# A decoder block on eight cores: attention in steps of two units, paired scores, projections in pieces

## The chip, the cores and the metric

The kernel runs on one Trainium2 chip, on all 8 cores; each core computes one element of the batch, with no traffic between cores. The metric is the device time of the slowest core, in microseconds.

## What is computed

One decoder block for x of 2048 x 1024 per core: a conditioned SwiGLU FFN, then two token mixers side by side (a chunked retention and a differential attention), merged by gates, then a second FFN and a final norm. The change concerns the differential attention: 8 heads, each with two maps of 64 dimensions for queries and keys and one value of 128 dimensions.

```python
def diff_attention(q, k, v, lam):
    # q, k: (B, H, 2, S, 64); v: (B, H, S, 128)
    slopes = jnp.exp2(-8.0 * (jnp.arange(H) + 1.0) / H)
    bias = -slopes[:, None, None] * dist          # dist = query position - key position
    s = einsum('bhmqd,bhmkd->bhmqk', q, k) * scale + bias[None, :, None]
    s = where(dist >= 0, s, -inf)
    p = softmax(s, axis=-1)
    a = p[:, :, 0] - lam * p[:, :, 1]
    return einsum('bhqk,bhkd->bhqd', a, v)        # then an rmsnorm over the 128 dimensions
```

## The kernel before

The program is written engine by engine: TensorE (`pe_...`), ScalarE (`act_...`), VectorE (`dve_...`), GpSimd (`pool_...`) and SyncE (`sp_...`), each with its own list of instructions in the order of the code, tied together by semaphores. The stages follow one another: start and first FFN, retention (`pe_ret`), attention (`pe_diff`, L1341), merge, second FFN, end. There is no scheduler: the loops and a few tables of numbers set the order.

Attention works on the transposed scores. For a head, the 2048 queries are four blocks of 512 (qb), the keys sixteen tiles of 128 (kt). A unit is one (qb, kt) with kt up to 4 qb + 3, so block 0 has 4 units, block 1 has 8, block 2 12 and block 3 16: NU = 40 units per head (`UNITS`, L1172). The last four units of a block lie on the diagonal; they compute only 512, 384, 256 and 128 columns and add a mask to their first 128 by one more matmul with the identity (L1321).

Per unit, TensorE computes the scores of both maps into one of two pairs of PSUM banks (`pe_diff_scores`, L1308), ScalarE takes the exponential of both at once into one of four buffers d_P (`act_diff`, L1374), and two units later TensorE multiplies by the values (`pe_diff_pv`, L1325): up to eight matmuls of 128 x 129, where column 129 is a column of ones that collects the softmax sum. All accumulators of a block stand in banks 4 to 6. Once the block's last PV is done, VectorE takes reciprocals of the sums and scales the accumulators into d_oall (`dve_diff_epi1`, L1401 and L1403); from then on the first PV of the next block may write the banks (`pe.wait_ge(s.d_oall, ...)` in `pe_diff_pv`). The rest of the epilogue (`dve_diff_epi2`, L1411 to L1424) combines the maps, squares, sums, lets GpSimd compute the power -1/2 (L1233), scales four pieces into d_n, and SyncE transposes them by DMA.

The position term is in the scores' matmul. Map 0 uses partitions 0 to 63 for the head's 64 dimensions and 64 to 69 for six rows of position constants; map 1 uses partitions 64 to 127 for its dimensions and 0 to 5 for the constants, with zeros (cleared by GpSimd, `pool_diff_clear`) between. So d_Q and d_K exist per head parity and per map, and `sp_diff_ali` loads the constants for each head by four small DMAs.

Projections: the q, k and v of the next head are computed by the same TensorE loop. One group gives 128 rows by 512 columns: eight matmuls of 512 columns for q or k (L1294), 32 matmuls of 128 columns for v (L1298). There are 12 groups per head, i = 0 to 7 alternating q and k, 8 to 11 v. While head h runs, group i of head h + 1 stands in unit `PROJ_AT[i]` between the scores and the PV; it goes to bank 7 and VectorE evacuates it (`dve_diff_evac`) before the next group may start. Q and K take two evacuations of 64 partitions each (L1387, L1388, L1390, L1391), V one (L1384). Head 0's groups stand in the last steps of the retention stage (`pe_ret`, `dve_ret`) in banks 0 and 1. The last head has no projections beside it.

The wait that starts a head is for all 12 of its evacuations (`pe.wait_ge(s.d_ev, 12 * (h + 1))`). Weights for head h + 2 are issued by GpSimd's queue at the start of head h, ahead of the four powers of head h (`pool_diff`).

```python
UNITS = [(qb, kt) for qb in range(NB) for kt in range(4 * qb + 4)]
LAG = 2
PROJ_AT = (2, 6, 9, 12, 14, 17, 20, 23, 26, 29, 32, 35)
```

On VectorE, the loop `dve_diff` runs over the same units g: first the evacuation of the group at g, then the rest of the epilogue of a block that ended at g - 1, then the start of the epilogue of a block that ends at g.

## Time and profile before

| | |
|---|---|
| median of 3 runs | 2482.31 us (2480.59 to 2701.81) |
| the profiled execution | 2483.24 us |
| its span on the slowest core (core 5) | 2481.7 us |
| spans of the eight cores | 2470.5 to 2481.7 us |
| mean granted TensorE clock, per core | 0.960 to 0.969 |
| TensorE matmuls busy | 2278.2 us (92%) |
| VectorE busy | 1178.9 us (48%) |
| ScalarE busy | 841.6 us (34%) |
| GpSimd busy | 273.9 us (11%) |

Busy times are sums of recorded durations. Matmuls overlap, so what a matmul costs its successor is read from start to start. The clock is given as a share of 2.4 GHz; 1.0 is that level and 0.5 the 1.2 GHz level, and a mean between the two tells how long the lower level held.

### The profile page before, as it was taken

How to read it: one execution, taken by the hardware profiler on the slowest of the kernel's cores; microseconds unless marked ns; L12 is line 12 of the kernel's file. 1: busy time of each engine (PE TensorE's matmuls, PEld its weight loads, DVE VectorE, ACT ScalarE, POOL GpSimd, SP SyncE). 2: the span in 40 equal slices, each digit the busy share in tenths (PEclk: the TensorE clock that was granted, in tenths of full speed). 3: DMA queues.
4: the chain of work that ended last, by engine and by line, in shares of the span. 5: the costliest groups of instructions: out<-in, count | busy, mean ns of one | idle time of the engine just before them, and what ended most of it. 6: DMA issues, size and time to landing. Idle time of an engine off the chain costs nothing.

```text
span 2481.7 us, 43054 instructions; the slowest of 8 cores (2470.5 to 2481.7 us)
## 1 busy us (share of the span) xinstructions
PE 2278.2 (92%) x15160; PEld 1312.2 (53%) x15160; DVE 1178.9 (48%) x2226; ACT 841.6 (34%) x1315; POOL 273.9 (11%) x288
## 2 busy tenths in 40 slices
PE   4899999999999999789999986999997799999986
PEld 3444444443444444466666665888875344444433
DVE  3433144265656656655555553555556333244255
ACT  4411100154555555355555555111125321100122
POOL 1000000021111111210001102000013100000021
PEclk8899999999999999899999998999998899999988
DMA  9864463731040411313232207786554024230102
GB/s 216 110 85 69 68 92 47 100 35 18 18 69 18 77 27 22 51 30 32 33 33 33 33 20 95 189 184 150 167 149 87 6 34 69 34 52 1 18 23 114
DMA packets 167918, 167.85 MB, mean 68 GB/s; under 512 B 47200, under 2 KB 146528, under 8 KB 163616
## 3 DMA queue, kind: packets, MB, share of 16 engines
q0 software_dynamic: 111136, 85.01, 26.6%
q1 hardware_dynamic: 56576, 80.09, 10.9%
q8 instruction: 130, 2.13, 0.3%
q14 instruction: 76, 0.62, 0.1%
HBM read 225.96 MB, written 19.92 MB: 99 GB/s over the span
## 4 chain that ended last, share of the span: by engine, by line
PE 80%; DVE 8%; issue 3%; ACT 3%; DMA 3%; POOL 2%; DVEq 0%; SPq 0%; POOLq 0%; ACTq 0%
PE psum L616 12%; PE psum L588 12%; PE psum L594 12%; PE psum L930 9%; PE psum L927 4%; PE psum L1335 4%; PE psum L1537 4%; PE psum L1318 4%; PE psum L1549 4%; PE psum L1294 4%; PE psum L1298 2%; PE psum L1527 2%; PE psum L1565 2%; DMA xs<-x 2%; PE psum L993 1%
## 5 line engine op out<-in xcount | busy, mean ns | idle before, releaser
L588 PE MATMUL psum<-hT,wA 128*128 128x512 bf16 x1408 | 340.6, 386 | 24.7 <-ACT sa L648 21.4
L658 DVE TENSOR_TENSOR actb<-psum,sa 128x512 bf16<-128x512 f32 x176 | 121.2, 691 | 497.7 <-PE psum L594 472.3
L1374 ACT ACTIVATE d_P<-psum 128x1024 bf16<-128x1024 f32 (+1 forms) x320 | 276.1, 895 | 209.2 <-PE psum L1318 123.0
L594 PE MATMUL psum<-hT,wA 128*128 128x512 bf16 x1408 | 334.4, 380 | 0.0
L648 ACT ACTIVATE sa<-psum 128x512 bf16<-128x512 f32 x176 | 104.6, 597 | 677.4 <-PE psum L588 677.4
L616 PE MATMUL psum<-actb,wB 128*128 128x512 bf16 x1408 | 319.2, 386 | 2.0 <-DVE actb L658 2.0
L667 DVE SCALAR_TENSOR_TENSOR xT<-psum,gatef,xT 128x512 f32<-128x512 f32 x256 | 191.7, 750 | 127.6 <-PE psum L616 114.0
L588 PEld LDWEIGHTS psum<-hT,wA 128*128 128x128 bf16 x1408 | 138.2, 99 | 195.3 <-issue 37.2
L616 PEld LDWEIGHTS psum<-actb,wB 128*128 128x128 bf16 x1408 | 139.5, 99 | 179.5 <-issue 25.5
L594 PEld LDWEIGHTS psum<-hT,wA 128*128 128x128 bf16 x1408 | 138.5, 98 | 168.7 <-issue 4.7
L1335 PE MATMUL psum<-d_V,d_P 128*128 128x129 bf16 x2176 | 183.1, 226 | 26.0 <-DVE d_oall L1403 25.9
L1318 PE MATMUL psum<-d_Q,d_K 70*128 70x512 bf16 (+7 forms) x640 | 186.8, 362 | 15.1 <-ACT d_P L1374 15.0
L1335 PEld LDWEIGHTS psum<-d_V,d_P 128*128 128x128 bf16 x2176 | 149.9, 101 | 83.0 <-issue 38.7
L1107 DVE SCALAR_TENSOR_TENSOR r_R<-r_R,psum 128x512 f32<-128x512 f32 x120 | 82.0, 683 | 121.6 <-PE psum L993 121.5
L1604 ACT ACTIVATE m_s<-psum 128x256 f32<-128x256 f32 x128 | 47.9, 385 | 265.5 <-PE psum L1537 265.5
L1294 PE MATMUL psum<-hT,wB 128*128 128x512 bf16 x512 | 123.4, 386 | 13.6 <-DVE d_K L1388 10.5
L930 PE MATMUL psum<-wA,hT 128*128 128x512 bf16 x512 | 122.6, 383 | 4.2 <-ACT r_v L1011 4.2
L1549 PE MATMUL psum<-m_gin,wA 128*128 128x256 bf16 x1024 | 122.2, 273 | 0.6 <-DMA m_gin<-ret_sp 0.5
L927 PE MATMUL psum<-hT,wA 128*128 128x512 bf16 x512 | 120.9, 379 | 0.0
L1549 PEld LDWEIGHTS psum<-m_gin,wA 128*128 128x128 bf16 x1024 | 100.0, 98 | 12.7 <-issue 1.1
L1622 DVE SCALAR_TENSOR_TENSOR xT<-psum,gatef,xT 128x256 f32<-128x256 f32 x256 | 102.7, 474 | 0.0
L897 POOL TENSOR_TENSOR r_mv<-r_mv,nhalf 128x1 f32<-128x1 f32 x64 | 47.3, 739 | 397.2 <-DVE r_mv L1122 397.2
(154 smaller groups left out, 2851.5 us busy)
## 6 DMA issues: line engine op xcount, KB each, us to landing
m_gin<-ret_sp SPq DMA_DIRECT2D x32, 1024.0 KB, 7.2
wA<-w_ffn_in POOLq DMA_DIRECT2D x20, 1024.0 KB, 17.0
wC<-w_cond POOLq DMA_DIRECT2D x14, 1024.0 KB, 11.3
m_din<-diff_sp SPq DMA_DIRECT2D x32, 384.0 KB, 4.9
wB<-w_ffn_out POOLq DMA_DIRECT2D x10, 1024.0 KB, 13.7
xs<-x SPq DMA_DIRECT2D x16, 512.0 KB, 11.6
ret_sp<-r_gst SPq DMA_DIRECT2D x32, 256.0 KB, 3.3
out<-ost SPq DMA_DIRECT2D x16, 512.0 KB, 2.7
```

Of the source, the lines that this page charges most:

```text
L588: a = pe.matmul(pa[:, :], lhsT=wa[:, kc, ft * 128:(ft + 1) * 128], rhs=t.hT[:, kc, tsl(tb)], start=kc == 0, stop=kc == KC - 1)
L594: b = pe.matmul(pb[:, :], lhsT=wb[:, kc, ft * 128:(ft + 1) * 128], rhs=t.hT[:, kc, tsl(tb)], start=kc == 0, stop=kc == KC - 1)
L616: o = pe.matmul(po[:, :], lhsT=wo[:, ft, dc * 128:(dc + 1) * 128], rhs=t.actb[q % 2][:, ft, tsl(tb)], start=(q, ft) == terms[0], stop=(q, ...
L658: dve.tensor_tensor(out=t.actb[c % 2][:, ft, tsl(tb)], in0=t.ps[2 + n % 2][:, :], in1=t.sa[n % 2][:, :], op=ALU.mult).then_inc(s.f_act[i], 1)
L667: dve.scalar_tensor_tensor(out=t.xT[:, dc, tsl(tb)], in0=t.ps[OUT_BANK[m]][:, :], scalar=t.gatef[:, i * 8 + dc:i * 8 + dc + 1], in1=t.xT[: ...
L927: i = pe.matmul(r_bank(t, p)[:, :], lhsT=w[:, kc, cc * 128:(cc + 1) * 128], rhs=t.hT[:, kc, tsl(tb)], start=kc == 0, stop=kc == KC - 1)
L930: i = pe.matmul(r_bank(t, p)[:, :], lhsT=t.hT[:, kc, tok], rhs=(wv if part == 1 else wg)[:, kc, :], start=kc == 0, stop=kc == KC - 1)
L1294: m = pe.matmul(bank[:, :], lhsT=w[:, kc, :], rhs=t.hT[:, kc, tsl(i // 2)], start=kc == 0, stop=kc == KC - 1)
L1318: i = pe.matmul(bank[:, off:512], lhsT=t.d_K[qkv_set(h)][m][r, tsl(kt, 128)], rhs=t.d_Q[qkv_set(h)][m][r, qb * 512 + off:(qb + 1) * 512], ...
L1335: i = pe.matmul(acc(t, slot, 129), lhsT=t.d_P[g % 4][:, m, j * 128:(j + 1) * 128], rhs=t.d_V[qkv_set(h)][:, kt, 0:129], start=kt == 0 and ...
L1374: act.activation(out=t.d_P[g % 4][:, :, off:512], in_=t.psum[:, 1024 * (g % 2):1024 * (g % 2 + 1)].rearrange("p (m c) -> p m c", m=2)[:, : ...
L1549: i = pe.matmul(t.ps[4 * yc + 2][:, 0:TB], lhsT=wro[:, kc, ys], rhs=t.m_gin[k % 2][:, kc, :], start=kc == 0, stop=kc == 15)
```

## The change

The loop over units becomes one over steps of two units (NS = 20 per head): scores of both units, then the PV of both units of the step before. The rest of the change:

- Scores: d_Q and d_K hold both maps in one tile of 128 partitions per head parity. Map 0's matmul uses partitions 0 to 63, map 1's 64 to 127, and they stand next to each other. In heads 0 to 2 (N_EXT = 3) the position constants are in tiles of their own, d_XQ and d_XK, at the same halves, and a second pair of matmuls adds them. In heads 3 to 7 the key's part of the position term is a bias per partition of the exponential, relative to the block's start; the query's part is left out, as it cancels in the softmax. The masks follow as two matmuls.
- Projections: the groups are ordered by block of columns (q, k, v of tb 0, then of tb 1, ...). A group is cut in pieces given in eighths. A piece stands either in the middle of a step (MID, behind its scores) or at its end (POST, behind its PVs), by the tables PIECES (heads 0 to 6, eleven groups) and PIECES_LAST (head 7, seven groups). A head therefore starts with only part of its groups done, and each block waits for its own (`12 * h + 3 * FIRST_STEP.index(step) + 3`).
- Evacuations: one operation of 128 partitions for Q or K instead of two of 64.
- VectorE's epilogue is cut in four; per step p: evacuations of groups that end at p MID, epi2 and epi3 of a block that ended at step p - 2, epi4 of one at p - 3, epi1 of one at p - 1.
- GpSimd issues the weights of head h + 2 after the third power of head h; the merge stage's first weights after the last power of head 6.
- SyncE loads position constants for heads 0 to 2 alone.

On TensorE in head 4, before, from the group in unit 2 to the first units of block 1 (d_Q_136 and 137 are the maps 0 and 1, d_P and d_V the exponentials and values; L1294 is a group, L1318 scores, L1321 a mask, L1335 PV):

```order
L1294 MATMUL psum<-hT,wB_49 128x512 x8
L1335 MATMUL psum<-d_V_141,d_P_143 128x129 x8
L1318 MATMUL psum<-d_Q_136,d_K_138 128x128
L1321 MATMUL psum<-umask,idb 128x128
L1318 MATMUL psum<-d_Q_137,d_K_139 128x128
L1321 MATMUL psum<-umask,idb 128x128
L1335 MATMUL psum<-d_V_141,d_P_144 128x129 x6
L1318 MATMUL psum<-d_Q_136,d_K_138 128x512
L1318 MATMUL psum<-d_Q_137,d_K_139 128x512
L1335 MATMUL psum<-d_V_141,d_P_145 128x129 x4
```

A unit's two scores stand with a mask between them, and the PV of a unit behind the scores of another. And now, at the same place (d_Q_137 holds both maps; L1333 is the scores, L1341 the masks, L1355 the PV, L1306 a piece of a Q or K group):

```order
L1333 MATMUL psum<-d_Q_137,d_K_138 128x256 x2
L1341 MATMUL psum<-umask,idb 128x128 x2
L1333 MATMUL psum<-d_Q_137,d_K_138 128x128 x2
L1341 MATMUL psum<-umask,idb 128x128 x2
L1310 MATMUL psum<-wB_50,hT 128x128 x16
L1355 MATMUL psum<-d_V_142,d_P_144 128x129 x8
L1355 MATMUL psum<-d_V_142,d_P_145 128x129 x6
L1333 MATMUL psum<-d_Q_137,d_K_138 128x512 x4
L1355 MATMUL psum<-d_V_142,d_P_146 128x129 x4
L1355 MATMUL psum<-d_V_142,d_P_141 128x129 x2
L1306 MATMUL psum<-hT,wB_50 128x512 x4
L1333 MATMUL psum<-d_Q_137,d_K_138 128x512 x4
```

Scores of one unit and PV of another alternated before; now the scores of two units and the PVs of two units follow one another, and a half of a group stands behind the last PV of block 0. The first PV of block 1 follows after the last row here and the group's other half.

On VectorE between the end of head 3 and the first epilogue of head 4, before (d_oall is the scaled accumulator; its first row here ends head 3's last block, its last one block 0 of head 4):

```order
L1403 TENSOR_TENSOR d_oall<-psum,d_rr 128x1152
L1390 TENSOR_SCALAR d_Q_132<-psum 64x512
L1391 TENSOR_SCALAR d_Q_133<-psum 64x512
L1411 SCALAR_TENSOR_TENSOR d_o<-d_oall,neglam 128x512
L1414 TENSOR_TENSOR d_oall<-d_o 128x512
L1416 TENSOR_REDUCE d_ss<-d_oall 128x4
L1418 TENSOR_SCALAR d_vr<-d_ss 128x4
L1424 SCALAR_TENSOR_TENSOR d_n_149<-d_o,d_rms,sublnB 128x128 x4
L1401 RECIPROCAL d_rr<-psum 128x9
L1403 TENSOR_TENSOR d_oall<-psum,d_rr 128x1152
```

The first d_oall of the new head stands behind the whole epilogue of the old one. And now:

```order
L1435 TENSOR_TENSOR d_oall<-psum,d_rr 128x1152
L1418 CAST d_V_142<-psum 128x4x128
L1443 SCALAR_TENSOR_TENSOR d_o<-d_oall,neglam 128x512
L1446 TENSOR_TENSOR d_oall<-d_o 128x512
L1452 TENSOR_REDUCE d_ss<-d_oall 128x4
L1454 TENSOR_SCALAR d_vr<-d_ss 128x4
L1464 SCALAR_TENSOR_TENSOR d_n_150<-d_o,d_rms,sublnB 128x128 x4
L1433 RECIPROCAL d_rr<-psum 128x9
L1435 TENSOR_TENSOR d_oall<-psum,d_rr 128x1152
```

The order is the same but for the evacuation, which is one operation for two.

The diff at its core:

```diff
-LAG = 2
-QB_LAST = [UNITS.index((qb, 4 * qb + 3)) for qb in range(NB)]
-PROJ_AT = (2, 6, 9, 12, 14, 17, 20, 23, 26, 29, 32, 35)
+NS = NU // 2
+FIRST_STEP = [UNITS.index((qb, 0)) // 2 for qb in range(NB)]
+LAST_STEP = [UNITS.index((qb, 4 * qb + 3)) // 2 for qb in range(NB)]
 ACC = 130
+N_EXT = 3
+MID, POST = 0, 1
+PIECES = [[(0, POST, 4), (1, MID, 4)],
+          [(2, POST, 4), (3, MID, 4)],
+          [(3, POST, 4), (4, MID, 4)],
...
+PIECES_LAST = [[(0, POST, 4), (1, MID, 4)],
+               [(2, POST, 4), (3, MID, 4)],
...
+
+
+def pieces_at(p, where):
+
+    h, step = divmod(p, NS)
+    if h > 7:
+        return []
     out = []
-    for g in range(7 * NU):
-        h, u = divmod(g, NU)
-        if h < 7 and u in PROJ_AT:
-            out.append(("g", h + 1, PROJ_AT.index(u)))
+    for n, parts in enumerate(PIECES if h < 7 else PIECES_LAST):
+        lo = 0
+        for at, place, count in parts:
+            if (at, place) == (step, where):
+                out.append(divmod(12 + len(PIECES) * h + n, 12) + (lo, lo + count))
+            lo += count
     return out
 
 
-def epi_at(g):
-
-    h, u = divmod(g - LAG, NU)
-    return 4 * h + QB_LAST.index(u) if g >= LAG and h < 8 and u in QB_LAST else None
-
-
-B7 = bank7_uses()
+def epi_at(p):
+
+    h, step = divmod(p, NS)
+    return 4 * h + LAST_STEP.index(step) if 0 <= h < 8 and step in LAST_STEP else None
 
 
...
-        if h == 7:
-            pool_merge_load(pool, d, t, s, 0)
         for qb in range(NB):
             e = 4 * h + qb
             pool.wait_ge(s.d_var, e + 1)
             pool.tensor_tensor(out=t.d_rms[:, :], in0=t.d_vr[:, :], in1=t.nhalf[:, 0:4], op=ALU.pow).then_inc(s.d_pow, 1)
+            if qb == 2 and h + 2 < 8:
+                pool_diff_load(pool, d, t, s, h + 2)
+            if e == 27:
+                pool_merge_load(pool, d, t, s, 0)
 
 
...
+    elif lo == 0:
+        pe.wait_ge(s.d_ev, 12 * h + i)
+    bank = t.ps[i % 2 if h == 0 else 7]
+    tb, part = divmod(i, 3)
+    if part < 2:
+        w = wk if part else wq
+        for kc in range(lo, hi):
+            m = pe.matmul(bank[:, :], lhsT=w[:, kc, :], rhs=t.hT[:, kc, tsl(tb)], start=kc == 0, stop=kc == KC - 1)
     else:
-        pe_bank7(pe, s, ("g", h, i))
-        bank = t.ps[7]
-    if i < 8:
-        w = wk if i % 2 else wq
-        for kc in range(KC):
-            m = pe.matmul(bank[:, :], lhsT=w[:, kc, :], rhs=t.hT[:, kc, tsl(i // 2)], start=kc == 0, stop=kc == KC - 1)
-    else:
-        for j in range(4):
-            for kc in range(KC):
-                m = pe.matmul(bank[:, j * 128:(j + 1) * 128], lhsT=t.hT[:, kc, tsl((i - 8) * 4 + j, 128)],
-                              rhs=wv[:, kc, :], start=kc == 0, stop=kc == KC - 1)
-    m.then_inc(s.d_pj, 1)
+        for n in range(4 * lo, 4 * hi):
+            j, kc = divmod(n, KC)
+            m = pe.matmul(bank[:, j * 128:(j + 1) * 128], lhsT=t.hT[:, kc, tsl(tb * 4 + j, 128)],
+                          rhs=wv[:, kc, :], start=kc == 0, stop=kc == KC - 1)
+    if hi == 8:
+        m.then_inc(s.d_pj, 1)
 
 
 def acc(t, slot, n):
...
         pe.wait_ge(s.d_exp, g - 1)
+    k = qkv_set(h)
+    banks = [t.ps[2 * (g % 2) + m] for m in range(2)]
+    half = [slice(0, 64), slice(64, 128)]
+    q, kk = slice(qb * 512 + off, (qb + 1) * 512), tsl(kt, 128)
     for m in range(2):
-        r = slice(0, 70) if m == 0 else slice(0, 128)
-        bank = t.ps[2 * (g % 2) + m]
-        i = pe.matmul(bank[:, off:512], lhsT=t.d_K[qkv_set(h)][m][r, tsl(kt, 128)],
-                      rhs=t.d_Q[qkv_set(h)][m][r, qb * 512 + off:(qb + 1) * 512], start=True, stop=j < 0)
-        if j >= 0:
-            i = pe.matmul(bank[:, off:off + 128], lhsT=t.idb[:, :], rhs=t.umask[:, :], start=False, stop=True)
+        i = pe.matmul(banks[m][:, off:512], lhsT=t.d_K[k][half[m], kk], rhs=t.d_Q[k][half[m], q], start=True,
+                      stop=j < 0 and h >= N_EXT)
+    if h < N_EXT:
+        for m in range(2):
+            i = pe.matmul(banks[m][:, off:512], lhsT=t.d_XK[k][half[m], kk], rhs=t.d_XQ[k][half[m], q], start=False,
+                          stop=j < 0)
+    if j >= 0:
+        for m in range(2):
+            i = pe.matmul(banks[m][:, off:off + 128], lhsT=t.idb[:, :], rhs=t.umask[:, :], start=False, stop=True)
     i.then_inc(s.d_sc, 1)
 
 
 
+def pe_diff_pieces(pe, t, s, p, where):
+    for h, i, lo, hi in pieces_at(p, where):
+        pe_diff_proj(pe, t, s, h, i, lo, hi)
+
+
 def pe_diff(pe, t, s):
-    for g in range(8 * NU + LAG + 1):
-        h, u = divmod(g, NU)
+    for p in range(8 * NS + 1):
+        h, step = divmod(p, NS)
+        if p == 0:
+            pe.wait_ge(s.d_ev, 12)
+        elif h < 8 and step in FIRST_STEP:
+            pe.wait_ge(s.d_ev, 12 * h + 3 * FIRST_STEP.index(step) + 3)
+        if h < N_EXT and step == 0:
+            pe.wait_ge(s.d_ali[h % 2], 64 * (h // 2 + 1))
         if h < 8:
-            if u == 0:
-                pe.wait_ge(s.d_ev, 12 * (h + 1))
-                pe.wait_ge(s.d_ali[h % 2], 64 * (h // 2 + 1))
-            if g == 1:
+            pe_diff_scores(pe, t, s, 2 * p)
+            if p == 0:
                 pe.wait_ge(s.r_osb, 64)
-            pe_diff_scores(pe, t, s, g)
-            if g == 2:
-                pe.wait_ge(s.r_gst, 64)
-            if h < 7 and u in PROJ_AT:
-                pe_diff_proj(pe, t, s, h + 1, PROJ_AT.index(u))
-        if g == LAG:
+            pe_diff_scores(pe, t, s, 2 * p + 1)
+        if p == 0:
+            pe.wait_ge(s.r_gst, 64)
+        pe_diff_pieces(pe, t, s, p, MID)
+        if p == 1:
             pe.wait_ge(s.r_R, 240)
             pe.wait_ge(s.d_mset, 1)
-        if LAG <= g < 8 * NU + LAG:
-            pe_diff_pv(pe, t, s, g - LAG)
+        if p >= 1:
+            pe_diff_pv(pe, t, s, 2 * p - 2)
+            pe_diff_pv(pe, t, s, 2 * p - 1)
+        pe_diff_pieces(pe, t, s, p, POST)
 
 
 def act_diff(act, t, s):
...
             act.wait_ge(s.d_pv, g - 3)
         act.activation(out=t.d_P[g % 4][:, :, off:512],
                        in_=t.psum[:, 1024 * (g % 2):1024 * (g % 2 + 1)].rearrange("p (m c) -> p m c", m=2)[:, :, off:512],
-                       func=AF.Exp).then_inc(s.d_exp, 1)
+                       func=AF.Exp, bias=t.abias[:, col:col + 1] if h >= N_EXT else 0.0).then_inc(s.d_exp, 1)
 
 
 def dve_diff_evac(dve, t, s, h, i):
     k = qkv_set(h)
...
+    if part == 2:
+        dve.tensor_copy(out=t.d_V[k][:, 4 * tb:4 * tb + 4, 0:128],
                         in_=bank[:, :].rearrange("p (a b) -> p a b", a=4)).then_inc(s.d_ev, 1)
-    elif i % 2:
-        dve.tensor_copy(out=t.d_K[k][0][0:64, tsl(i // 2)], in_=bank[0:64, :])
-        dve.tensor_copy(out=t.d_K[k][1][64:128, tsl(i // 2)], in_=bank[64:128, :]).then_inc(s.d_ev, 1)
+    elif part == 1:
+        dve.tensor_copy(out=t.d_K[k][:, tsl(tb)], in_=bank[:, :]).then_inc(s.d_ev, 1)
     else:
-        dve.tensor_scalar(out=t.d_Q[k][0][0:64, tsl(i // 2)], in0=bank[0:64, :], scalar1=0.125, scalar2=None, op0=ALU.mult)
-        dve.tensor_scalar(out=t.d_Q[k][1][64:128, tsl(i // 2)], in0=bank[64:128, :], scalar1=0.125, scalar2=None,
+        dve.tensor_scalar(out=t.d_Q[k][:, tsl(tb)], in0=bank[:, :], scalar1=0.125, scalar2=None,
                           op0=ALU.mult).then_inc(s.d_ev, 1)
 
 
 def dve_diff_epi1(dve, t, s, e):
 
     h, qb = divmod(e, 4)
-    dve.wait_ge(s.d_pv, h * NU + QB_LAST[qb] + 1)
+    dve.wait_ge(s.d_pv, h * NU + 2 * LAST_STEP[qb] + 2)
     p = t.psum[:, 2048:3584].rearrange("p (b c) -> p b c", b=3)[:, :, 0:3 * ACC].rearrange("p b (a c) -> p b a c", c=ACC)
     r = t.d_rr
     dve.reciprocal(out=r[:, :].rearrange("p (b a c) -> p b a c", b=3, c=1), in_=p[:, :, :, 128:129]).then_inc(s.d_e, 1)
...
-        h, u = divmod(g, NU)
-        if g == 2:
+    for p in range(8 * NS + 3):
+        if p == 1:
             dve.wait_ge(s.d_z, 6)
-        if g == LAG + 3:
+        if p == 2:
             dve.wait_ge(s.rsp[1], 32 * 8)
-        if h < 7 and u in PROJ_AT:
-            dve_diff_evac(dve, t, s, h + 1, PROJ_AT.index(u))
-        if epi_at(g - 1) is not None:
-            dve_diff_epi2(dve, t, s, epi_at(g - 1))
-        if epi_at(g) is not None:
-            dve_diff_epi1(dve, t, s, epi_at(g))
+        for h, i, lo, hi in pieces_at(p, MID):
+            if hi == 8:
+                dve_diff_evac(dve, t, s, h, i)
+        if epi_at(p - 2) is not None:
+            dve_diff_epi2(dve, t, s, epi_at(p - 2))
+            dve_diff_epi3(dve, t, s, epi_at(p - 2))
+        if epi_at(p - 3) is not None:
+            dve_diff_epi4(dve, t, s, epi_at(p - 3))
+        if epi_at(p - 1) is not None:
+            dve_diff_epi1(dve, t, s, epi_at(p - 1))
 
 
 
```

## Rows read from the trace of the kernel before

**Rows 1.** Lines L1318 and L1335: durations in ns min/median/max, first and last start in us.

```profile
L1318 PEld LDWEIGHTS psum<-d_Q,d_K x640: 95/98/152, 1042.1 to 1529.2; 70*128 70x128 bf16 x160
L1318 PE MATMUL psum<-d_Q,d_K x640: 216/379/634, 1042.2 to 1529.3; 70*128 70x512 bf16 x128, 70*128 70x256 bf16 x32
L1335 PE MATMUL psum<-d_V,d_P x2176: 217/220/315, 1049.8 to 1530.3; 128*128 128x129 bf16 x198
```

**Rows 2.** Stretches: us, then PE, PEld, DVE, ACT, POOL busy, clock, DMA share, GB/s.

```profile
1105.00:1168.00 63.00, 56.56 (x578) 39.09 (x577) 33.57 (x60) 34.55 (x41) 6.67 (x7) 0.97 0.33 32
1168.00:1231.00 63.00, 56.84 (x566) 39.10 (x565) 33.57 (x60) 33.80 (x40) 6.68 (x7) 0.95 0.28 32
...
1483.00:1531.00 48.00, 39.90 (x417) 28.78 (x416) 20.23 (x42) 35.78 (x43) 8.52 (x9) 0.93 0.65 78
```

**Rows 3.** TensorE in order of time, head 2: start us, us, what.

```profile
1190.01 1.89 PE L1294 MATMUL psum<-hT,wB 128*128 128x512 bf16 x8
1191.73 0.39 PE L1335 MATMUL psum<-d_V,d_P 128*128 128x129 bf16 x4
...
1205.78 0.33 PE L1318 MATMUL psum<-d_Q,d_K 70*128 70x384 bf16 x1
1205.95 0.22 PE L1321 MATMUL psum<-umask,idb 128*128 128x128 bf16 x1
1206.01 0.32 PE L1318 MATMUL psum<-d_Q,d_K 128*128 128x384 bf16 x1
...
1212.19 1.95 PE L1298 MATMUL psum<-wB,hT 128*128 128x128 bf16 x32
1213.97 0.62 PE L1335 MATMUL psum<-d_V,d_P 128*128 128x129 bf16 x8
1214.43 0.60 PE L1318 MATMUL psum<-d_Q,d_K 70*128 70x512 bf16 x2
1214.87 0.61 PE L1335 MATMUL psum<-d_V,d_P 128*128 128x129 bf16 x8
```

**Rows 4.** TensorE in order of time: head 2's second block, and head 7's first scores.

```profile
1171.82 0.62 PE L1335 MATMUL psum<-d_V,d_P 128*128 128x129 bf16 x8
...
1180.45 1.03 PE L1335 MATMUL psum<-d_V,d_P 128*128 128x129 bf16 x8 [3.37 <-DVE d_oall L1403]
...
1187.73 0.62 PE L1335 MATMUL psum<-d_V,d_P 128*128 128x129 bf16 x8
...
1484.28 0.38 PE L1318 MATMUL psum<-d_Q,d_K 70*128 70x512 bf16 x1
```

**Rows 5.** What TensorE waited for in the stage: us, times, longest.

```profile
PE psum L1335 <- DVE d_oall L1403: 25.9, 10, 3.4
PE psum L1318 <- ACT d_P L1374: 15.0, 25, 1.7
PE psum L1294 <- DVE d_K L1388: 8.0, 14, 0.7
```

**Rows 6.** ScalarE: the last block in order of time; two groups by shape.

```profile
1518.54 11.56 ACT L1374 ACTIVATE d_P<-psum 128x1024 bf16<-128x1024 f32 x13 [0.82 <-PE psum L1318]
...
L1374 ACT ACTIVATE d_P<-psum 128x512 bf16<-128x512 f32 x32 | 19.1, 598 | 14.1 <-PE psum L1321 12.7
...
L1023 ACT ACTIVATE r_nbf<-r_osb,r_mv 128x512 bf16<-128x512 f32 x3 | 2.4, 811 | 7.6 <-DVE r_mv L1091 7.6
```

**Rows 7.** VectorE in order of time at the same block border of head 2.

```profile
1172.09 0.68 DVE L1390 TENSOR_SCALAR d_Q<-psum 64x512 bf16<-64x512 f32 x1 [1.08 <-PE psum L1294]
...
1178.62 0.22 DVE L1401 RECIPROCAL d_rr<-psum 128x9 f32<-128x9 f32 x1
1178.94 1.36 DVE L1403 TENSOR_TENSOR d_oall<-psum,d_rr 128x1152 f32<-128x1152 f32 x1
```

**Rows 8.** TensorE in the retention stage's last steps, behind an evacuation.

```profile
1011.52 2.99 PE L1294 MATMUL psum<-hT,wB 128*128 128x512 bf16 x8 [2.43 <-DVE d_K L1388]
```

**Rows 9.** The heads' weight loads in the stage: KB each, median us to landing.

```profile
wB<-w_in POOLq DMA_DIRECT2D x18, 256.0 KB, 9.6
```

82 lines of the change are left out of this document (48 added, 34 removed).

## The prediction

> **What bounds the kernel now.** I read the cores and the page first, then the stage that the change touches. All cores lie within 0.5% of each other, and the profiled execution took 2483.24 us with a span of 2481.7 us. The attention stage runs from the first score matmul at 1042.2 us to the last PV matmul at 1530.3 us [rows 1]: 488.1 us, a fifth of the kernel. The table by stretches shows what bounds it: in a head's 63 us TensorE is busy for 56.8, VectorE for 33.6 and ScalarE for 34 [rows 2]. So TensorE bounds seven heads. In the last head, which has no projections beside it, TensorE falls to 39.9 of 48 us and ScalarE rises to 35.8: there both set the pace.
>
> How long a piece keeps TensorE is read from starts, since durations overlap [rows 3]. Eight PV matmuls take 1214.43 - 1213.97 = 0.46 us (0.057 each), a pair of 512-column scores 0.44 (0.22 each), 384 columns 0.165, 256 columns 0.11, 128 columns and a mask 0.06 each, a projection group 1.73 us (Q, K) or 1.79 us (V). A head has 40 units: 28 of 512 columns and 4 each of 384, 256 and 128. Its scores take 28 x 0.44 + 4 x 2 x (0.165 + 0.11 + 0.057) = 15.0 us, its 32 masks 1.8, its 272 PV matmuls (2176 / 8) 15.4, twelve groups 8 x 1.73 + 4 x 1.79 = 21.0: 53.2 us. But a head lasts (1484.3 - 1042.2) / 7 = 63.2 us [rows 1, 4]. The other 10 us are waits and a low clock. The largest wait is at the first PV of a head's second block: 3.37 us until VectorE has emptied the accumulators, after which eight PV matmuls take 0.82 us instead of 0.46, that is the 1.2 GHz level, until about 1187.7 [rows 4]. The list of waits has 25.9 us for this wait over the stage, 15.0 us for scores behind the exponential and 8.0 us for a projection behind the evacuation of its bank [rows 5]. The mean clock is 0.95 and 0.97 in turn [rows 2], 0.94 in the first head, 0.957 over seven heads: 4.3% of 63 us, 2.7 us per head.
>
> **The change part by part.**
>
> *Scores by halves.* A unit's two scores now use partitions 0 to 63 and 64 to 127, one right behind the other. If the two halves of the array work at the same time, a pair costs 0.22 us for 0.44; a head's scores fall by half, 15.0 to 7.5 us. Heads 3 to 7 get this whole. Heads 0 to 2 add a second pair for the position term, 64 rows each, and stay at 15.0. No row of before has two matmuls on different row halves, so this is bounded: 0.22 us per pair (full overlap) to 0.44 (none). I take full overlap.
> The Trainium skill (TensorE: Matmul & The Clock Gate, Packing small matmuls) says that matmuls on distinct row groups run concurrently, with starts about 4 ns apart; by that a pair would cost 0.22 us, the end that I took. No row here shows it.
>
> *Going between half-array and full-array matmuls.* PV, masks and projections use all 128 rows, so each step goes from full to half and back. A step of two full units changes twice. A step with diagonal units changes four times, because the two scores, the two masks, the next scores and the next masks alternate. A head has 12 steps of the first kind and 8 of the second: 24 + 32 = 56 changes. Nothing in this trace has such a change. The lower bound is 0. For the upper, a 128-column matmul lasts 0.22 us but its follower starts after 0.057 [rows 3], a tail of 0.164 us which could stand open, and behind it a weight load of 0.098 [rows 1] that isn't loaded ahead: 0.262 us. I take 0.057 us, the place of one more 128-column matmul: nearer to 0, because in every row of this trace the follower starts under the tail of the one ahead of it.
> The Trainium skill speaks against the change at this point (TensorEngine Tiling (Array Packing), Key Properties): a change of tiling mode drains TensorE. If drain means until the last result has landed, the price is near the upper bounds; if it means until the array is empty, near mine.
>
> *Projections.* A group is cut in pieces, half of it ahead of and half behind the scores of a block's first step, and a head gets eleven groups (11 x 1.75 = 19.3 us) and the last head seven (12.3 us). The work is the same, 84 groups; 12.3 us moves into the head where TensorE had room.
>
> *ScalarE.* Thirteen exponentials started by one another take 11.56 us, 0.89 us each [rows 6], so a step of two full units needs at least 1.78 us. A step without pieces in heads 3 to 7 has 0.44 + 0.91 = 1.35 us on TensorE, and ScalarE becomes its bound. Heads 3 to 7 get a bias operand for the position term. An activation of the same 512 columns with two operands per partition takes 811 ns beside 598 without [rows 6]; so the bias costs from 0 to 0.21 us, which at the upper end makes a step 0.42 us longer on ScalarE: about 10 us over the stage, nearly all of it in head 7 and the last steps of heads 3 to 6. I take 0, since that row reads another memory and has an operand more.
> By steps, heads 3 to 6 have on TensorE 7.5 + 1.8 + 15.4 + 19.3 = 44.0 us, and pieces stand in all steps, so ScalarE's 1.78 us is hardly ever longer (0.1 us). Heads 0 to 2 have 51.5 us. In head 7 the pieces end with step 10; steps 12 to 17 are ScalarE's, 6 x 1.78 us, for 1.35, and with steps 2 and 6 the sum is 37.0 + 3.9 = 40.9 us. Of the changes' cost, 12 in those steps are hidden.
>
> *The wait at the second block stays.* This is the step that the diff alone hides. In VectorE's order the last head's epilogue (the square, the sum, the power by GpSimd, the four scalings) still stands ahead of the epilogue of block 0, which the first PV of block 1 waits for, and it still starts behind the evacuation of a projection that ends in the head's second step. In before the chain from the projection's last matmul (1171.82, where the next PV starts) to the released PV (1180.45) took 8.63 us [rows 4, 7], of which one evacuation of 0.69 goes: 7.9 us. TensorE now has, from there to that PV, PV 0.80 + scores 0.44 + PV 0.34 + piece 0.87 + scores 0.44 + piece 0.87 = 3.8 us in heads 3 to 7, with a score that waits for the exponential 4.2, and 4.6 in heads 0 to 2. It waits 3.7 us and 3.3 us: 28.4 us in all, for 25.9 now. The clock loss behind it stays at 2.7 us per head. The other block borders have 2.2 us of pieces and scores against the 1.9 us that VectorE needs (0.22 + 1.36 and its hand-over [rows 7]) and are covered, but for 0.1 to 0.4.
>
> *The rest.* Of the 4.1 us per head that are neither (63.2 - 53.2 - 3.2 - 2.7), I leave 1.5: the evacuation of Q and K is one operation of 0.69 us for two, and it lies beside a PV of 0.91; the waits of a score for ScalarE at block starts fall on pieces. In the retention stage, TensorE waited 2.43 us for the second half of such an evacuation [rows 8]; the single operation (0.69 us less each time) takes about 1 us off there and, by my estimate, as much off the later ones: -2.0 us. SP issues 12 small loads for 32, and GpSimd its weight loads after a head's third block instead of ahead of it; they have over seven steps, over 15 us, and landed in 9.6 us before [rows 9]: nothing. GpSimd's last power waits behind no more than three issues.
>
> **The sum.** Heads 0 to 2: 3 x (51.5 + 3.3 + 2.7 + 1.5) = 177.0. Heads 3 to 6: 4 x (44.1 + 3.7 + 2.7 + 1.5) = 208.0. Head 7: 40.9 + 3.7 + 2.7 + 1.2 = 48.5. Together 433.5 us. Changes of half and full: (8 x 56 - 12) x 0.057 = 436 x 0.057 = 24.9. The stage takes 458.4 us for 488.1, -29.7, and with the retention -31.7: 2483.2 - 31.7 = 2451.5 us, for a profiled execution that lies 0.9 us above the median of 2482.31.
>
> **The rivals.**
> - *Changes cost nothing.* 2483.2 - 54.6 - 2.0 = 2426.6 us; with some waits gone too, down to 2412. For it: weight loads of 0.098 us are hidden behind matmuls everywhere in the trace. Against: nothing in this trace changes the array's shape.
> - *A change costs the open tail (slower).* With 0.164 us each it is 436 x 0.164 = 71.5 us and 2426.6 + 71.5 = 2498 us; with the load open as well, 0.262 us, 114 us and 2541 us. Place: ahead of each score pair and behind it, 56 times a head. It decides from 55.7 / 436 = 0.128 us on, where it has eaten the whole gain. The 0.164 us is seen at every matmul's end, which speaks for it; that the follower starts under it all the same, against.
> - *The pairs don't overlap.* Then every pair costs 7.5 us more per head in heads 3 to 7 and 15 in heads 0 to 2: 11 x 7.5 = 82 us less some 2 hidden: 2531 us.
> - *The wait at the second block is covered after all*, say because VectorE runs further ahead than by my chain. Then 28.4 us of wait and up to 21.6 us of clock (8 x 2.7) go: 2401 us. Against it stands VectorE's order.
>
> **How the numbers follow.** Forecast (a change costs 0.03 to 0.11 us, 2440 to 2474 us): 0.46. Changes nearly free (2412 to 2440): 0.21. Open tail (2474 to 2508): 0.14. Tail and load (2541): 0.06. No overlap (2531): 0.06. Wait covered (2401): 0.07. The range leaves out the last three: 2412 to 2508. A difference of 2% (49.6 us: below 2432.7, above 2531.9) is about what a measurement of this kernel can tell from no change. Faster: 0.07, 0.18 of the 0.21 and 0.03 of the forecast, 0.28. Slower: 0.06, half of no overlap and 0.01 of the open tail, 0.10. Within: 0.62.
>
> **What would show it.** Start-to-start of a score pair's two matmuls: a few ns, and the next full-array matmul 0.22 to 0.3 us behind, against 0.44 if they don't overlap. From the last score of a step to the PV behind it and from a PV to the score behind it: 0.06 us more than streaming. Head lengths near 62 us for heads 0 to 2, 55 for 3 to 6, 51 for head 7. The wait of PV for the accumulators still at 25 to 30 us, once per head, with the 1.2 GHz level behind it. ScalarE back to back in steps 12 to 17 of the last head alone. The forecast is wrong if heads 0 to 2 and heads 3 to 6 differ by other than some 7 us (then the overlap is not what I took), or if that wait is gone.

## The result, and the profile after

The changed kernel takes 2469.94 us (median of 5 runs, 2469.5 to 2470.8) for 2481.20: 11.3 us less, a ratio of 0.9955 with an interval of 0.9937 to 0.9972. Forecast was 2451.5. The direction is right and the size less than half of what was forecast. Times here are medians of executions in which no cores were slowed down (the 2482.31 us ahead of the prediction has a slowed one among its three), while ratios and intervals also take in a few with two slowed cores, and of *no_bias* only the times are used, as its profile is of a slowed execution.

The profiled execution took 2469.57 us with a span of 2468.0. The first score matmul starts at 1034.2 us (median of the cores) for 1041.1 before, and the attention stage lasts 481.6 us for 486.8. So some 7 us of the gain lie ahead of the stage, in the retention steps, and only some 5 us in the stage, where 29.7 were forecast.

The table by stretches of the changed kernel, one line a head (us; then PE, PEld, DVE, ACT and POOL busy, TensorE's granted clock, DMA share, GB/s), answers to [rows 2]:

```profile
1035.04:1098.60 63.56, 61.99 (x634) 34.25 (x634) 22.09 (x41) 35.78 (x43) 9.32 (x9) 0.96 0.30 46
1098.60:1162.10 63.50, 58.50 (x647) 34.55 (x645) 26.83 (x51) 34.49 (x41) 6.68 (x7) 1.00 0.32 32
1162.10:1225.50 63.40, 58.88 (x638) 34.69 (x637) 26.68 (x51) 32.86 (x39) 6.68 (x7) 0.97 0.23 31
...
1284.50:1343.70 59.20, 53.59 (x571) 33.65 (x568) 26.74 (x52) 37.15 (x40) 6.68 (x7) 0.97 0.33 33
1343.70:1403.90 60.20, 54.61 (x573) 33.78 (x570) 26.84 (x52) 37.15 (x40) 6.68 (x7) 0.94 0.27 34
...
1463.00:1519.00 56.00, 48.50 (x523) 31.31 (x522) 24.36 (x49) 36.81 (x40) 8.52 (x9) 0.94 0.66 67
```

Heads 0 to 2 last 63.5 us (forecast 62), heads 3 to 6 59.4 (forecast 55), head 7 56 (forecast 51): four to five microseconds too many wherever the position term isn't a second pair of matmuls. VectorE fell from 33.6 to 26.8 us a head by the single evacuations, and bounds nothing by its sum.

TensorE in order of time, head 3, from a diagonal step over the border to block 1 (start, us, what; answers to [rows 3, 4]):

```profile
1229.54 0.96 PE L1355 MATMUL psum<-d_V,d_P 128*128 128x129 bf16 x14
1230.43 0.60 PE L1333 MATMUL psum<-d_Q,d_K 64*128 64x512 bf16 x4
1230.97 0.52 PE L1355 MATMUL psum<-d_V,d_P 128*128 128x129 bf16 x6
...
1233.57 1.04 PE L1306 MATMUL psum<-hT,wB 128*128 128x512 bf16 x4
1237.25 1.07 PE L1355 MATMUL psum<-d_V,d_P 128*128 128x129 bf16 x16 [2.64 <-DVE d_oall L1435]
1238.15 1.86 PE L1310 MATMUL psum<-wB,hT 128*128 128x128 bf16 x16
1239.95 0.61 PE L1333 MATMUL psum<-d_Q,d_K 64*128 64x512 bf16 x2
```

Two things are read here. Four 512-column scores take 1230.97 - 1230.43 = 0.54 us, where four streamed one by one would take 0.88: the pairs overlap, 2 x 0.22, and 0.10 is left for going back to the full array. The other way costs the same: 14 PV matmuls stream in 0.80 us, and the score behind them starts after 1230.43 - 1229.54 = 0.89. And the large wait is still there, 2.64 us for the accumulators; what follows it runs at the 1.2 GHz level (16 matmuls of L1310 in 1.80 us, where they stream in 0.89 and a change follows).

A projection piece shows both prices apart from the rest of a step. Same view, two steps later in the head:

```profile
1271.11 0.61 PE L1306 MATMUL psum<-hT,wB 128*128 128x512 bf16 x2
1271.55 1.07 PE L1355 MATMUL psum<-d_V,d_P 128*128 128x129 bf16 x16
1272.46 0.38 PE L1306 MATMUL psum<-hT,wB 128*128 128x512 bf16 x1
1272.77 0.39 PE L1333 MATMUL psum<-d_Q,d_K 64*128 64x512 bf16 x2
```

Ahead of a PV two matmuls of 512 columns take 0.44 us, 0.22 each; ahead of a score one takes 1272.77 - 1272.46 = 0.31. A change of half and full is 0.09 to 0.10 us, in either direction. The Trainium skill says that a change of tiling mode drains TensorE (TensorEngine Tiling (Array Packing), Key Properties). The trace agrees that it costs something at each change read here, and the cost lies between the two readings that the prediction gave of it, nearer to the lower.

What TensorE waited for in the stage (us, times, longest; answers to [rows 5]):

```profile
PE psum L1355 <- DVE d_oall L1435: 17.6, 7, 2.6
PE psum L1333 <- ACT d_P L1407: 8.1, 21, 0.7
PE psum L1310 <- DVE d_K L1421: 3.8, 7, 0.6
PE psum L1306 <- DVE d_Q L1423: 3.7, 8, 0.6
PE psum L1306 <- DVE d_V L1418: 3.2, 6, 0.6
```

The wait for the accumulators fell from 25.9 to 17.6 us and the one for the exponential from 15.0 to 8.1. The three last lines are one wait, for the single bank of the projections: 10.7 us, for 8.0 on the line shown before and 1.3 on another for d_Q.

ScalarE in the last head (the chain that [rows 6] showed for before):

```profile
1502.57 12.43 ACT L1407 ACTIVATE d_P<-psum,abias 128x1024 bf16<-128x1024 f32 x12 [0.45 <-PE psum L1333]
```

and two groups of the page, the exponential with and without the bias operand (busy, mean ns; idle before):

```profile
L1407 ACT ACTIVATE d_P<-psum,abias 128x1024 bf16<-128x1024 f32 x200 | 185.4, 983 | 107.7 <-PE psum L1341 63.1
...
L1407 ACT ACTIVATE d_P<-psum 128x1024 bf16<-128x1024 f32 (+1 forms) x120 | 101.2, 894 | 86.2 <-PE psum L1337 47.7
```

The means of the page take in the shorter shapes, in the same proportions; of 1024 columns alone they are 1112 and 1022 ns. Back to back, from one start to the next, an exponential with the bias takes (12.43 - 1.11) / 11 = 1.03 us, and one without (11.56 - 1.02) / 12 = 0.88 in the kernel before. So one lasts 0.09 us longer and its follower starts 0.15 us later.

### The profile page after: what moved, and what is told of

Read it like the earlier page. It is cut to its first block, busy times and chain, and to the rows that moved or that the text cites. A ratio compares the mean times of both kernels' runs of the same rounds, so it can differ in the third digit from the quotient of the medians.

```text
span 2468.0 us, 43466 instructions; the slowest of 8 cores (2458.8 to 2468.0 us)
## 1 busy us (share of the span) xinstructions
PE 2275.6 (92%) x15400; PEld 1272.8 (52%) x15400; DVE 1129.4 (46%) x2162; ACT 851.4 (34%) x1315; POOL 273.8 (11%) x288
## 4 chain that ended last, share of the span: by engine, by line
PE 80%; DVE 7%; issue 4%; DMA 4%; ACT 3%; POOL 2%; DVEq 0%; SPq 0%; ACTq 0%; POOLq 0%
PE psum L616 12%; PE psum L588 12%; PE psum L594 12%; PE psum L930 9%; PE psum L927 4%; PE psum L1306 4%; PE psum L1592 4%; PE psum L1580 3%; PE psum L1355 3%; PE psum L1333 3%; PE psum L1310 2%; PE psum L1570 2%; DMA xs<-x 2%; PE psum L1608 2%; DMA m_gin<-ret_sp 2%
## 5 line engine op out<-in xcount | busy, mean ns | idle before, releaser
L616 PEld LDWEIGHTS psum<-actb,wB 128*128 128x128 bf16 x1408 | 139.1, 99 | 179.0 <-issue 25.1
L1407 ACT ACTIVATE d_P<-psum,abias 128x1024 bf16<-128x1024 f32 x200 | 185.4, 983 | 107.7 <-PE psum L1341 63.1
L1355 PE MATMUL psum<-d_V,d_P 128*128 128x129 bf16 x2176 | 153.0, 223 | 17.6 <-DVE d_oall L1435 17.6
L1355 PEld LDWEIGHTS psum<-d_V,d_P 128*128 128x128 bf16 x2176 | 135.7, 99 | 44.3 <-issue 25.2
L1306 PE MATMUL psum<-hT,wB 128*128 128x512 bf16 x512 | 146.4, 391 | 8.1 <-DVE d_Q L1423 3.7
L1407 ACT ACTIVATE d_P<-psum 128x1024 bf16<-128x1024 f32 (+1 forms) x120 | 101.2, 894 | 86.2 <-PE psum L1337 47.7
L1333 PE MATMUL psum<-d_Q,d_K 64*128 64x512 bf16 (+3 forms) x640 | 109.8, 357 | 9.1 <-ACT d_P L1407 8.1
L1592 PEld LDWEIGHTS psum<-m_gin,wA 128*128 128x128 bf16 x1024 | 100.0, 98 | 13.6 <-issue 2.0
## 6 DMA issues: line engine op xcount, KB each, us to landing
wC<-w_cond POOLq DMA_DIRECT2D x14, 1024.0 KB, 11.7
```

The source lines that it names most:

```text
L616: o = pe.matmul(po[:, :], lhsT=wo[:, ft, dc * 128:(dc + 1) * 128], rhs=t.actb[q % 2][:, ft, tsl(tb)], start=(q, ft) == terms[0], stop=(q, ...
L1306: m = pe.matmul(bank[:, :], lhsT=w[:, kc, :], rhs=t.hT[:, kc, tsl(tb)], start=kc == 0, stop=kc == KC - 1)
L1333: i = pe.matmul(banks[m][:, off:512], lhsT=t.d_K[k][half[m], kk], rhs=t.d_Q[k][half[m], q], start=True, stop=j < 0 and h >= N_EXT)
L1355: i = pe.matmul(acc(t, slot, 129), lhsT=t.d_P[g % 4][:, m, j * 128:(j + 1) * 128], rhs=t.d_V[qkv_set(h)][:, kt, 0:129], start=kt == 0 and ...
L1407: act.activation(out=t.d_P[g % 4][:, :, off:512], in_=t.psum[:, 1024 * (g % 2):1024 * (g % 2 + 1)].rearrange("p (m c) -> p m c", m=2)[:, : ...
L1592: i = pe.matmul(t.ps[4 * yc + 2][:, 0:TB], lhsT=wro[:, kc, ys], rhs=t.m_gin[k % 2][:, kc, :], start=kc == 0, stop=kc == 15)
```

## The experiments

Twelve kernels were run. "Changed kernel" is the one above, at 2469.9 us; ratios are to the kernel before on the same chip, stage lengths are medians of the eight cores. The experiments ran on three other chips, where the changed kernel was not run; the kernel before took 2481.2 us on the first (*full_rows*, *more_changes*, *full_rows_more*, *dve_order*), 2480.4 on the second (*two_evacs_head0*, *no_bias*, *bias_from_head1*, *masks_last*) and 2479.8 on the third (the others). So a difference of 1 or 2 us between kernels of different chips shows nothing. Of the first four kernels the theory was that the 0.10 us changes and VectorE's order had eaten the gain; the rival was that the pairs bring next to nothing because a wait always takes their place.

**Full rows.** Heads 3 to 7 compute each score over all 128 rows, so pairs don't overlap and there are no changes there. The two maps aren't kept apart in these heads:

```diff
     for m in range(2):
-        i = pe.matmul(banks[m][:, off:512], lhsT=t.d_K[k][half[m], kk], rhs=t.d_Q[k][half[m], q], start=True,
+        hm = half[m] if h < N_EXT else slice(0, 128)
+        i = pe.matmul(banks[m][:, off:512], lhsT=t.d_K[k][hm, kk], rhs=t.d_Q[k][hm, q], start=True,
```

> In heads 3 to 7 the two scores of a unit use all 128 rows (so both banks get the sum of the two maps: the separate maps are left out there). No change between half and full array is left in these heads, and no overlap. Streaming grows by 7.5 us per head, 37.5 us in all; 5 x 56 = 280 changes go. Theory (pairs overlap fully, a change costs 0.10 us, as the changed kernel's starts show): +37.5 - 28 = +9.5 us, 2479 us. My prediction's price (0.057): +37.5 - 16 = +21.5 us, 2491 us. Rival (pairs don't overlap): 28 us less, 2442 us.

Measured 2464.9 us (2464.1 to 2467.1), 0.9914 [0.9880, 0.9947]; stage 474.1 us. It is 5 us faster than the changed kernel, where the theory had it 9 us slower: the theory fell. The streams are as expected. TensorE in order of time, head 4, at the border to block 1:

```profile
1286.98 0.96 PE L1356 MATMUL psum<-d_V,d_P 128*128 128x129 bf16 x14
1287.78 1.03 PE L1334 MATMUL psum<-d_Q,d_K 128*128 128x512 bf16 x4
1288.64 0.51 PE L1356 MATMUL psum<-d_V,d_P 128*128 128x129 bf16 x6
...
1294.68 1.07 PE L1356 MATMUL psum<-d_V,d_P 128*128 128x129 bf16 x16 [2.44 <-DVE d_oall L1436]
1295.59 1.03 PE L1306 MATMUL psum<-hT,wB 128*128 128x512 bf16 x4
1296.45 0.59 PE L1334 MATMUL psum<-d_Q,d_K 128*128 128x512 bf16 x2
```

Four scores take 0.86 us for 0.54 of the pairs. With the 0.10 at the entry this is a gain of 0.24 us for a step of two full units by pairing. At a step of diagonal units it is a loss (four changes; 0.05 to 0.27 us): 12 x 0.24 - 8 x 0.16 = 1.6 us a head, not the 7.5 of the scores alone. Yet the wait of 2.44 us is followed here by matmuls at full clock (L1306 x4 in 0.86 us). The table by stretches has a clock of 1.00 in all of heads 4 to 7, of which the first and the last:

```profile
1280.00:1338.00 58.00, 53.36 (x570) 37.18 (x569) 26.75 (x51) 37.30 (x41) 6.68 (x7) 1.00 0.23 30
...
1454.00:1510.00 56.00, 49.98 (x557) 35.34 (x556) 24.95 (x48) 39.29 (x44) 8.52 (x9) 1.00 0.56 67
```

In the changed kernel the same four heads had 0.97, 0.94, 0.97 and 0.94, a loss of 59.2 x 0.03 + 60.2 x 0.06 + 59.1 x 0.03 + 56 x 0.06 = 10.5 us. That is the most that it can be, as part of a fall can lie in the wait itself: in head 7 the matmuls behind the wait lose 2.6 us by their starts, and 3.4 by the clock. Eight microseconds of streaming lost (5 x 1.6), 10.5 of clock won, 3.0 of waits for the exponential (8.1 to 5.1), 1.5 for the bank and 1.1 for the accumulators: 8 us, for 7.5 measured in the stage. This adds up, but no run separates the clock from the rest.

**More changes, and its control.** The first PV unit of a step goes between its two score pairs, which makes 144 changes more; the control does the same with full rows, where only heads 0 to 2 have changes (54 more). The code is cut to its core:

```diff
+        split = p >= 1 and (step - 1) not in FIRST_STEP
+        if split:
+            pe_diff_pv(pe, t, s, 2 * p - 2)
+        if h < 8:
+            pe_diff_scores(pe, t, s, 2 * p + 1)
         pe_diff_pieces(pe, t, s, p, MID)
         if p >= 1:
-            pe_diff_pv(pe, t, s, 2 * p - 2)
+            if not split:
+                pe_diff_pv(pe, t, s, 2 * p - 2)
             pe_diff_pv(pe, t, s, 2 * p - 1)
```

> The first PV unit of a step stands between the two score pairs (not in the first PV step of a block). Nine steps of a head then change the array twice more, 18 x 8 = 144 changes in all; the work is the same. Theory (0.10 us each): +14 us, less what ScalarE hides in the last head, 2483 us. At 0.057 us: +8 us, 2478 us. Rival (the changes cost nothing, the gaps are something else): 2470 us, or faster, since exponentials are better spread.

> Both edits together: the interleaved order as in more_changes, heads 3 to 7 with all 128 rows in the scores as in full_rows (the separate maps left out there). A control: the order alone, without its changes in five of the eight heads. Theory (0.10 us): only 18 x 3 = 54 changes are added to full_rows, +5 us over it, 2484 us. If the order itself costs or gains time, the difference to full_rows shows it: +14 us or less than 0.

Measured 2492.1 us, 1.0015 [0.9978, 1.0051], and 2491 us (2489.1 to 2492.1), 1.0059 [1.0014, 1.0104]: 22 us over the changed kernel, and 26 over full rows. The control, with 54 added changes for 144, lost more. So the 22 us are no measure of a change's price. Most of them are the bank's: with one PV unit (0.46 us) instead of two (0.91) between a group's end and the next one's start, the evacuation is no longer covered. The waits of *more_changes* (us, times, longest):

```profile
PE psum L1306 <- DVE d_Q L1428: 10.1, 15, 0.8
PE psum L1310 <- DVE d_K L1426: 9.3, 15, 0.8
PE psum L1306 <- DVE d_V L1423: 7.6, 9, 1.0
```

27.0 us for 10.7 in the changed kernel, and 27.2 in the control for 9.2 in *full_rows*: 16 and 18 us. The control also lost the clock that *full_rows* had won, 0.97 for 1.00 in each of heads 4 to 7, which is up to 7 us. What the 144 changes cost in time can't be separated from this: at 0.10 us they would be 14 us, and 16 + 14 is more than the 22 measured, so a part is hidden under waits or made up for elsewhere. The price itself is seen again in the starts of *more_changes*, to the same value:

```profile
1264.34 0.39 PE L1333 MATMUL psum<-d_Q,d_K 64*128 64x512 bf16 x2
1264.66 0.63 PE L1355 MATMUL psum<-d_V,d_P 128*128 128x129 bf16 x8
1265.22 0.39 PE L1333 MATMUL psum<-d_Q,d_K 64*128 64x512 bf16 x2
1265.54 0.62 PE L1310 MATMUL psum<-wB,hT 128*128 128x128 bf16 x8
```

A pair 0.32 (0.22 + 0.10), eight PV 0.56 (0.46 + 0.10), a pair 0.32.

**VectorE's order.** The step named in the prediction, the epilogue of the last head ahead of the accumulators of the new one, is undone: epi2 first, then the evacuation, epi3, epi1, and the four scalings (epi4) last. Since epi2 may now overtake the scalings before it, it gets a wait on them (not shown):

```diff
+        if epi_at(p - 2) is not None:
+            dve_diff_epi2(dve, t, s, epi_at(p - 2))
         for h, i, lo, hi in pieces_at(p, MID):
             if hi == 8:
                 dve_diff_evac(dve, t, s, h, i)
         if epi_at(p - 2) is not None:
-            dve_diff_epi2(dve, t, s, epi_at(p - 2))
             dve_diff_epi3(dve, t, s, epi_at(p - 2))
-        if epi_at(p - 3) is not None:
-            dve_diff_epi4(dve, t, s, epi_at(p - 3))
         if epi_at(p - 1) is not None:
             dve_diff_epi1(dve, t, s, epi_at(p - 1))
+        if epi_at(p - 3) is not None:
+            dve_diff_epi4(dve, t, s, epi_at(p - 3))
```

> Only VectorE's order changes: the combining of the maps and the square ahead of the evacuation, then the row sums, then the new block's reciprocal and scaling, and only then the four scalings of the old block, which wait for GpSimd. Theory: the wait of the first PV of a head's second block (17.6 us in 7 waits) falls to under 3 us, and with it the stretches at 1.2 GHz behind it (about 4 us each, 2 us lost each time): -15 - 12 = -27 us, 2443 us. Rival (the wait moves to the projection that waits for its bank, as the evacuation is later): -3 to -8 us, 2464 us.

Measured 2454.1 us (2453.6 to 2454.6), 0.9894 [0.9821, 0.9966]; stage 466.4 us. 16 us less than the changed kernel, between the two expectations. VectorE in order of time at the border, first in the changed kernel:

```profile
1234.37 1.14 DVE L1464 SCALAR_TENSOR_TENSOR d_n<-d_o,d_rms,sublnB 128x128 bf16<-128x128 f32 x4 [1.35 <-POOL d_rms L1249]
1235.43 0.21 DVE L1433 RECIPROCAL d_rr<-psum 128x9 f32<-128x9 f32 x1
1235.74 1.36 DVE L1435 TENSOR_TENSOR d_oall<-psum,d_rr 128x1152 f32<-128x1152 f32 x1
```

and with the new order:

```profile
1285.63 1.36 DVE L1435 TENSOR_TENSOR d_oall<-psum,d_rr 128x1152 f32<-128x1152 f32 x1
1286.91 1.13 DVE L1466 SCALAR_TENSOR_TENSOR d_n<-d_o,d_rms,sublnB 128x128 bf16<-128x128 f32 x4
```

Before, VectorE idled 1.35 us for GpSimd's power and scaled for 1.06 us ahead of the accumulators; now it scales behind them. The wait for the accumulators is gone from the list and the clock is 1.00 from head 1 on. Not all of it is gained. TensorE, head 4, same place:

```profile
1287.85 1.07 PE L1355 MATMUL psum<-d_V,d_P 128*128 128x129 bf16 x16
1290.44 1.02 PE L1306 MATMUL psum<-hT,wB 128*128 128x512 bf16 x4 [1.52 <-DVE d_Q L1423]
```

The PV starts at once, and the next piece waits 1.52 us for its bank, as the evacuation now stands behind two accumulators. The bank's waits rose from 10.7 to 24.3 us, and those of scores behind an evacuation from 0.5 to 2.9.

**Two evacuations in head 0.** Only the groups computed in the retention steps are evacuated in halves again:

```diff
+    elif part == 1 and h == 0:
+        dve.tensor_copy(out=t.d_K[k][0:64, tsl(tb)], in_=bank[0:64, :])
+        dve.tensor_copy(out=t.d_K[k][64:128, tsl(tb)], in_=bank[64:128, :]).then_inc(s.d_ev, 1)
```

(and the same for Q.)

> Only head 0's q and k groups, which stand in the retention stage, are evacuated by two operations of 64 partitions again. Theory: single operations are what made the retention stage shorter than I forecast (the first score now starts 7 us earlier): with eight more operations of 0.69 us on VectorE, the first score starts 3 to 6 us later, 2474 to 2476 us. Rival (it was the new order q, k, v by blocks, which spreads the v groups): no change, 2470 us.

Measured 2472.4 us (2470.0 to 2474.0), 0.9944 [0.9899, 0.9988]; by the medians 2472.4 / 2480.4 = 0.9968, 2.5 us more than the changed kernel. The first score starts at 1037.2 us for 1034.2, and TensorE's waits for d_Q in those steps are 6.3 us for 3.5, one line of the changed kernel and one of this one:

```profile
1014.43 1.95 PE L1310 MATMUL psum<-wB,hT 128*128 128x128 bf16 x32 [0.78 <-DVE d_Q L1423]
```

```profile
1016.81 1.95 PE L1310 MATMUL psum<-wB,hT 128*128 128x128 bf16 x32 [1.48 <-DVE d_Q L1427]
```

0.70 us, one evacuation, in each of four steps: 3 of the 7 us won there are the single evacuation. The other 4 may belong to the new order of groups (q, k, v of one block of columns a step); no run isolates that.

**The bias.** Two kernels. In the first the exponentials of heads 3 to 7 have no bias (`bias=0.0`), so the position term is left out there; in the second the bias replaces the position pair from head 1 on (`N_EXT = 1`, with three small statistics tiles in one to make room), which keeps the result:

> Heads 3 to 7 take the exponential without the bias operand (the position term is left out there). Theory: with the bias, exponentials of 1024 elements stand 1.03 us apart, without 0.88; the last head's six steps that ScalarE sets lose 12 x 0.15 = 1.8 us by it, other heads little: 2467.5 us. Rival (ScalarE bounds heads 3 to 6 too): 24 x 0.15 = 3.6 us or more per head, 2452 us.

> N_EXT = 1: heads 1 and 2 take the position term as the bias as well, and their second score pairs go. Theory: the pairs cost 0.22 us each, 7.5 us per head, and these two heads become like head 3: 2 x (63.5 - 59.3) = -8 us, 2461 us, since the lower clock of heads 3 to 7 (0.94 to 0.97 against 1.00 in head 1) comes with it. Rival (the streaming is all that counts): -15 us, 2455 us.

Without the bias 2465.5 us (2464.2 to 2467.0), 0.9924 [0.9880, 0.9968]: 4.5 us less than the changed kernel, or 3.7 if each is counted from the kernel before on its own chip. So the bias isn't free, and costs about a quarter of what the rival had. With it from head 1 on 2465.1 us (2464.1 to 2465.6), 0.9924 [0.9869, 0.9978]; stage 474.6 us. Two heads lose their position pairs, streams of 7.5 us each, and the stage only 7 us in all.

**Masks last.** The masks of a step's two diagonal units go behind both score pairs, which takes 128 changes away (the code is cut):

```diff
             pe_diff_scores(pe, t, s, 2 * p + 1)
+            pe_diff_mask(pe, t, s, 2 * p)
+            pe_diff_mask(pe, t, s, 2 * p + 1)
```

> In a diagonal step the scores of both units stand first and the masks of both behind them: two changes between half and full array for four, 8 x 8 x 2 = 128 changes fewer. Theory (0.10 us each): -13 us, less what it costs that the first exponential of such a step starts 0.3 us later: 2458 us. Rival (the change is free and the exponential's delay counts): 2472 us.

Measured 2468 us (2466.4 to 2470.2), 0.9934 [0.9892, 0.9977]; stage 479.0. The 12.8 us of changes brought 2 us. TensorE, head 3, at a diagonal step:

```profile
1258.36 0.62 PE L1343 MATMUL psum<-d_Q,d_K 64*128 64x256 bf16 x4
1258.91 0.40 PE L1326 MATMUL psum<-umask,idb 128*128 128x128 bf16 x4
```

The four scores (256 and 128 columns in pairs) take 0.55 us, where they stream in 0.165 and a change costs 0.10. By the list the second pair now comes before its bank has been read by the exponential: the waits for d_P rose from 8.1 to 13.9 us (times 21 to 35). That is 5.8 of the some 11 us that are missing; where the others went isn't shown.

**Full rows with VectorE's order.** Without the waits at the second block, does overlap pay? (The two maps aren't kept apart in heads 3 to 7.)

> full_rows (heads 3 to 7 with all 128 rows in the scores, separate maps left out there) and dve_order together. full_rows was 4 to 5 us faster than the changed kernel where its starts say +1.9 us per head, 9.5 us slower, and its mean clock is 1.00 in heads 4 to 7 against 0.94 to 0.97. Theory (the falls of the clock behind the wait at the second block are what the halves lose; with that wait gone neither falls): 9 us over dve_order, 2463 us. Rival (half-array matmuls cost something beyond their starts, clock or no clock): equal to dve_order or faster, 2450 to 2454 us.

Measured 2454.7 us (2453.6 to 2457.9), 0.9903 [0.9887, 0.9918], and *dve_order* had 2454.1. Counted from the kernel before on their own chips they gain 25.1 and 27.1 us, so pairing is worth at most some 2 us here. The theory's 9 us are excluded, and the rival's number is about right. Its reason, that half-array matmuls cost something beyond their starts, isn't what the rows show. TensorE of *full_dve*, head 4, to be laid beside *dve_order* above:

```profile
1287.92 1.07 PE L1356 MATMUL psum<-d_V,d_P 128*128 128x129 bf16 x16
1290.32 1.02 PE L1306 MATMUL psum<-hT,wB 128*128 128x512 bf16 x4 [1.33 <-DVE d_Q L1424]
```

From the PV to the next piece it is 2.59 us with pairs and 2.40 here, of which 1.52 and 1.33 are the wait for the bank. On VectorE the time from the accumulators' scaling to this evacuation is the same (3.98 and 3.97 us), so what pairs gain ahead of the PV they wait behind it. Over the stage the bank's waits are 24.3 us with pairs and 22.2 without, those for the exponential 8.1 and 5.5. Scores behind an evacuation waited 2.9 and 1.6 us. So 2.1 + 2.6 + 1.3 = 6.0 of the 8 us that pairing streams less come back as waits, and 1.6 us are left in the stage's length (466.4 for 468.0 us).

**Combinations, and the kernel before with the order alone.** *dve_bias* is *dve_order* with the bias from head 1 on; *all_three* adds the masks last; *before_split* is the kernel before, where only VectorE's sequence changes (the accumulators of a block first, the scalings cut off and put three units later, the evacuation last):

```diff
-        if h < 7 and u in PROJ_AT:
-            dve_diff_evac(dve, t, s, h + 1, PROJ_AT.index(u))
-        if epi_at(g - 1) is not None:
-            dve_diff_epi2(dve, t, s, epi_at(g - 1))
         if epi_at(g) is not None:
             dve_diff_epi1(dve, t, s, epi_at(g))
+        if epi_at(g - 4) is not None:
+            dve_diff_epi4(dve, t, s, epi_at(g - 4))
+        if epi_at(g - 1) is not None:
+            dve_diff_epi2(dve, t, s, epi_at(g - 1))
+        if h < 7 and u in PROJ_AT:
+            dve_diff_evac(dve, t, s, h + 1, PROJ_AT.index(u))
```

> dve_order and N_EXT = 1 together. bias_from_head1 alone gave about 5 us and 7 in the stage. Theory (two heads go from 61.5 us to the 57 us of the others): -9 us from dve_order, 2445 us. Rival (without the wait these heads are set by ScalarE with its bias operand and by waits for the evacuation): -3 us, 2451 us.

> dve_order, N_EXT = 1 and masks_last together. masks_last alone gave 2 us where 128 changes fewer would give 13: its second score pair stands without the masks as a filler and waits for the exponential. Theory: -2 us from dve_bias, 2443 us. Rival (with less of other waits the delayed exponential counts): +2 us, 2447 us.

> The kernel before, with VectorE's order alone changed in the same way: the new block's reciprocal and scaling first, the four scalings of the old block three units later, the evacuations last. Theory: the wait for the accumulators (25.9 us in 10 waits) and the stretches at 1.2 GHz behind it are most of the distance between 53.2 and 63.2 us of a head, and belong to VectorE's order, not to what the change did: -15 to -25 us from before, 2460 us. Rival (the evacuations, now later, hold up the projections as much): no change, 2480 us.

*dve_bias* 2446.3 us, 0.9866 [0.9848, 0.9883], stage 457.2; *all_three* 2443.1, 0.9856 [0.9840, 0.9871], stage 455.6, the fastest version, three times the gain of the change; *before_split* 2464.3, 0.9938 [0.9920, 0.9955], stage 471.8. The last did to the kernel before, without any pairing, more than the whole change did. Its list of waits answers to [rows 5] line by line:

```profile
PE psum L1294 <- DVE d_K L1388: 15.8, 14, 2.1
PE psum L1294 <- DVE d_Q L1391: 8.0, 7, 1.1
...
PE psum L1335 <- DVE d_oall L1403: 3.6, 5, 0.9
```

22.3 us of waits for the accumulators went and 14.5 of waits for the bank came (23.8 for 8.0 and 1.3). The clock, below 1.00 in every head before, is 1.00 here in heads 1, 4 and 7 of the slowest core; so part of the gain is the clock's, as in *dve_order*.

## Why the prediction missed

By its own steps:

- *Overlap of the pairs* (0.22 us a pair): right, 4 scores in 0.54 us with one change. The Trainium skill's rule of concurrent row groups (TensorE: Matmul & The Clock Gate, Packing small matmuls) agrees with that row.
- *Price of a change*, 0.057 us with bounds of 0 and 0.262: mis-sized. It is 0.10, so 436 changes stream 43.6 us and not 24.9, which is 19 us. The forecast had picked a value near the lower bound because followers always start under the tail of the matmul ahead; across a change they start under only part of it. The break-even of 0.128 was nearly reached: by streams alone a head wins 1.6 us.
- *The bias at 0*: wrong, 0.15 us per exponential (1.03 for 0.88 apart), some 4 us in the time.
- *The wait at the second block stays*: right in kind, and the hidden step was the one that mattered. In heads 3 to 6 its size was 2.6 us, not 3.7: VectorE's chain took 7.71 us (1229.54 to 1237.25; forecast 7.9), but TensorE needed 5.1 us and not 4.2 for what lies beside it, through changes and waits. The forecast also counted the wait in all eight heads, and it occurs in seven: head 0 has no epilogue of a head ahead of it. 17.6 us in the list for 28.4, 11 us in the kernel's favour, of which 3.3 are that head.
- *The clock loss stays at 2.7 us a head*: nearly. Summed over the eight stretches above it is 16.7 us for 21.6. (The stretch left out there, head 3, reads 59.00 us at 0.97, and head 6 59.10 at 0.97.) But the loss isn't a constant: it was none in head 1 and 3.6 us in head 5, and *full_rows* has none in heads 4 to 7 on its slowest core. There the clock gave back more than the missing overlap cost.
- *The rest at 1.5 us a head* (11.7 in the stage): this is the step that failed most. What is left in the stage after streams, changes, the accumulators' wait and the clock is 481.6 - 433.5 - 43.6 + 28.4 + 21.6 + 11.7 - 17.6 - 16.7 = 31.9 us. The bank's waits are 10.7 of it and those for the exponential 8.1 (part of the bias's cost is in them); the other 13 us stand in none of the lines read here, and their cause stays open. The forecast had a 0.69 us evacuation hidden under a PV of 0.91, and the piece behind it came up to 0.6 us late. One such place in head 3: a group ends with eight matmuls that start at 1255.76 us, VectorE is busy with the four scalings of an epilogue from 1255.79 on, begins the evacuation at 1256.84, and the next piece starts at 1257.67 after a wait of 0.38.
- *Retention -2.0*: it gave 7. The single evacuation is 3 us of it, in four steps; the new order of the groups was not counted, and may be the other 4.
- *ScalarE's bound in steps 12 to 17 of head 7*: right, twelve exponentials without a gap.
- *The sign of being wrong*: heads 0 to 2 and 3 to 6 were to differ by some 7 us, "then the overlap is not what I took". They differ by 63.5 - 59.4 = 4.1 us, and the overlap is full all the same. Heads 3 to 6 lose more clock (2.2 us a head for 1.5), wait longer for the accumulators (2.6 for 1.6) and carry the bias. The sign was no test of the overlap.

Stage: 458.4 + 18.7 (changes) - 10.8 (accumulators) - 4.9 (clock) + 20.2 (rest) = 481.6. It closes because the rest is what was left, and so proves nothing by itself. With 5 us more from the retention this is the miss of 18.4.

Of the rivals none came out whole. "Changes free" and "no overlap" are excluded by the starts. The open tail has the mechanism, but its price lies between it and mine. "The wait covered" did not happen by itself, and *dve_order* made it happen: 16 us, not the 50 worked out for it. In the changed kernel the wait and the clock held 17.6 and 16.7 us and not 28.4 and 21.6. Of these 17.6 and up to 14.2 went (head 0 keeps its loss), and 13.6 of waits for the bank and 2.4 of scores behind an evacuation came, which leaves 15.8 for the 15.2 us by which the stage is shorter.

Not settled are also why *full_rows* keeps its clock behind nearly the same wait (see the last section), and how much of the retention's 4 us belongs to the order of the groups.

## What to carry to other kernels

Before the throughput of the bounding engine is raised, look at what it waits for: here a reordering on VectorE, busy for about half of a head, gave 16 us with either form of the scores, while the doubled score throughput gave at most some 2 us once VectorE's order was equal. Count the mode changes that a denser packing adds, and ask at every one of them what was hidden behind the time it saves: a single bank whose evacuation was nearly covered by a PV of 0.91 us was 16 us late over the stage once half of that PV moved. And if an experiment is to price an operation, give it a control in which the order changes and the operation doesn't: without *full_rows_more*, 144 changes would have been priced at 0.15 us each.

## What the runs showed of the hardware that was not expected

- A change between matmuls on 64 rows and on 128 rows costs 0.10 us, in either direction and with any neighbour (PV, mask, projection).
- Scores on the two row halves overlap fully: 0.22 us per pair of 512 columns.
- A per-partition bias from SBUF makes exponentials over 1024 columns follow one another 0.15 us later (1.03 us apart for 0.88), though one lasts only 0.09 us longer (1112 ns for 1022).
- A fall of the clock does not go by the length of the wait ahead of it. At the same place of the changed kernel TensorE waited 2.40 us in head 1 (with position pairs) and went on at full clock, and 2.30 us in head 7 and went on at the 1.2 GHz level. The two rows (16 PV matmuls stream in 0.91 us at full clock, and their busy time here is 1.07 and 1.89 us):

```profile
1109.27 1.07 PE L1355 MATMUL psum<-d_V,d_P 128*128 128x129 bf16 x16 [2.40 <-DVE d_oall L1435]
...
1474.68 1.89 PE L1355 MATMUL psum<-d_V,d_P 128*128 128x129 bf16 x16 [2.30 <-DVE d_oall L1435]
```

  It doesn't go by the position pairs either: core 2 waited the same 2.40 us in head 1 and fell (its 16 PV took 1.69 us from start to start).
- Nor does it go by the form of the scores ahead of the wait alone. On all eight cores the changed kernel's clock is below 1.00 in each of heads 3 to 7, and that of *full_rows* in heads 4 to 7 only once in 32 (core 1, head 6), with waits of 2.01 to 2.45 us there. But *full_rows_more* has the same full-array scores in heads 3 to 7 and waits of 2.00 to 2.45 us, and its clock is 0.97 in each of heads 4 to 7 on all cores. TensorE of it, head 3 (16 matmuls of L1310 take 1.67 us and not 0.89):

```profile
1248.81 1.08 PE L1356 MATMUL psum<-d_V,d_P 128*128 128x129 bf16 x16 [2.45 <-DVE d_oall L1441]
1249.72 1.88 PE L1310 MATMUL psum<-wB,hT 128*128 128x128 bf16 x16
```

  So what held the clock in *full_rows* is not the full-array scores alone; no run isolates it.
